# Attention by batches of head pairs over exact key ranges, with both projections put between the batches

**Trace summary.** The page is one execution under the profiler, slowest core; times in us unless marked ns, Lnnn a source line. Parts: engine busy times, 40 slices in busy tenths (PEclk is TensorE's granted clock), DMA queues, the critical chain, the costliest instruction groups (busy, mean ns, idle before and its releaser), DMA issues.

```text
span 1393.6 us, 18985 instructions
## 1 busy us (share of the span) xinstructions
PE 1280.2 (92%) x7334; PEld 910.5 (65%) x7334; DVE 641.8 (46%) x1264; ACT 538.8 (39%) x1013; POOL 89.9 (6%) x185
## 2 busy tenths in 40 slices
PE   7999898999987888999898889999899989989995
PEld 7999766744385457444597447644499987675442
DVE  5985576411264446111551445311379767751114
ACT  4554653422244333322341334322255546523221
POOL 2000332000010000000000000000000004310000
PEclk9999899899997568999999559999999999989998
DMA  7445215699831007799482115699634440185991
GB/s 289 161 173 180 86 38 196 284 364 418 368 133 49 1 30 302 307 416 421 156 258 98 42 54 226 251 414 421 288 124 175 159 174 35 62 331 228 415 420 53
DMA packets 47230, 299.68 MB, mean 215 GB/s; under 512 B 6755, under 2 KB 10019, under 8 KB 12067
## 3 DMA queue, kind: packets, MB, share of 16 engines
q1 hardware_dynamic: 44864, 291.00, 53.3%
q0 software_dynamic: 1984, 7.01, 2.0%
q10 hardware_dynamic: 290, 0.44, 0.1%
HBM read 295.81 MB, written 2.62 MB: 214 GB/s over the span
## 4 chain that ended last, share of the span: by engine, by line
PE 82%; DVE 9%; ACT 5%; issue 4%; POOL 1%; DMA 1%; ACTq 0%; POOLq 0%; DVEq 0%
PE ps L421 21%; PE ps L714 16%; PE ps L741 8%; PE ps L696 5%; PE ps L562 4%; PE ps L751 4%; PE ps L433 3%; PE ps L604 2%; PE ps L640 2%; PE ps L623 2%; PE ps L671 2%; DVE tile_lo L1153 2%; PE ps L622 2%; PE ps L661 1%; PE ps L538 1%
## 5 line engine op out<-in xcount | busy, mean ns | idle before, releaser
L421 PE MATMUL ps<-xt_parts,tile_hi 128*128 128x256 f32 x1696 | 314.9, 286 | 10.0 <-DVE tile_lo L1153 5.3
L421 PEld LDWEIGHTS ps<-xt_parts,tile_hi 128*128 128x128 f32 x1696 | 269.0, 194 | 12.8 <-issue 5.1
L853 ACT ACTIVATE tile_hi<-ring 128x1024 fp32r<-128x1024 f32 x154 | 162.9, 1061 | 245.2 <-PE ps L421 163.8
L1153 DVE TENSOR_TENSOR tile_lo<-ring,tile_hi 128x1024 fp32r<-128x1024 f32 x154 | 189.1, 1229 | 121.3 <-ACT tile_hi L853 121.1
L421 PE MATMUL ps<-xt_parts,tile_lo 128*128 128x256 f32 x848 | 241.4, 285 | 0.0
L714 PE MATMUL ps<-ring,xg 128*64 128x512 f32 x1024 | 225.4, 593 | 0.0
L714 PEld LDWEIGHTS ps<-ring,xg 128*64 128x64 f32 x1024 | 73.3, 137 | 144.3 <-issue 142.6
L421 PEld LDWEIGHTS ps<-xt_parts,tile_lo 128*128 128x128 f32 x848 | 164.3, 194 | 0.0
L1536 DVE TENSOR_TENSOR y_lo<-ps,y_hi 128x512 fp32r<-128x512 f32 x64 | 44.3, 692 | 194.6 <-ACT y_hi L1066 194.6
L741 PE MATMUL ps<-ring,hT 128*64 128x512 f32 x512 | 116.9, 598 | 3.8 <-ACT hT L1061 3.8
L562 PE MATMUL ps<-tile_hi,lhs_parts 128*128 128x512 f32 x256 | 96.2, 419 | 12.6 <-DVE x L1361 8.0
(11 more groups left out here) (244 smaller groups left out, 1832.2 us busy)
## 6 DMA issues: line engine op xcount, KB each, us to landing
ring<-in_moe_w SPq DMA_DIRECT2D x192, 1024.0 KB, 9.8
ring<-in_ssd_w_in SPq DMA_DIRECT2D x40, 1024.0 KB, 4.9
ring<-in_ssd_w_out SPq DMA_DIRECT2D x16, 1024.0 KB, 4.9
ring<-in_ca_w_in SPq DMA_DIRECT2D x12, 1024.0 KB, 11.9
ring<-in_swa_w_in SPq DMA_DIRECT2D x6, 1024.0 KB, 12.4
ring<-in_swa_w_out SPq DMA_DIRECT2D x4, 1024.0 KB, 5.0
ring<-in_ca_w_out SPq DMA_DIRECT2D x4, 1024.0 KB, 4.9
ln_gb<-in_ln_ffn_g POOLq DMA_DIRECT2D x4, 512.0 KB, 8.5
```

The lines of the kernel that those rows point to most:

```text
L421: t = pe.matmul(ps[pg % 4][:, c * T:c * T + T], w[:, c, k * P:k * P + P], xt_parts[:, part, k, :], start=i == 0 and m == 0, stop=i == KT - ...
L853: act.activation(hi, w, ACT.Copy).then_inc(S["tile_hi"], 1)
L1153: dve.tensor_tensor(lo, w, hi.bitcast(F32), ALU.subtract).then_inc(S["tile_lo"], 1)
```

**Old kernel.**

- median of three runs: 1398.12 us
- profiled execution, its own time / span: 1395.32 us / 1393.6 us
- mean granted TensorE clock: 0.918
- TensorE (PE) busy: 1280.2 us, 92% of the span
- VectorE (DVE) busy: 641.8 us, 46%
- ScalarE (ACT) busy: 538.8 us, 39%
- GpSimd (POOL) busy: 89.9 us, 6%
- chain that ended last: PE 82%, DVE 9%, ACT 5%

**Reference program.**

```python
# SWA: 16 query heads, 4 key heads, head size 64; per chunk of 64 queries a band of 2 chunks
scores = jnp.einsum("bcqhgd,bckhd->bchgqk", q, kb).astype(f32) * (Dh ** -0.5)
dist = jnp.abs((BC - 1) * CHUNK + qi - kj).astype(f32)
scores = scores - slopes[:, :, None, None] * dist
scores = jnp.where(valid[None, :, None, None, None, :], scores, -jnp.inf)
probs = jax.nn.softmax(jnp.concatenate([scores, sink], axis=-1), axis=-1)[..., :-1]
out = jnp.einsum("bchgqk,bckhd->bcqhgd", probs.astype(v.dtype), vb)
return out.reshape(b, s, H * Dh) @ w_out
...
# CA: 16 heads with keys of their own; per chunk of 64 queries all chunks up to its own (SEQ is 256)
sc = jnp.einsum("bqhd,bkhd->bhqk", qc, kc).astype(f32) * scale + bias
p = jax.nn.softmax(jnp.where(valid, sc, -jnp.inf), axis=-1)
return jnp.einsum("bhqk,bkhd->bqhd", p.astype(vc.dtype), vc)
```

**Change tried.** The work of a step is now one chunk of 64 queries for several head pairs, the even head on partitions 0 to 63 and the odd one on 64 to 127. SWA has 8 batches of 4 pairs with 64 or 128 keys; CA has 12 batches of 4 or 2 pairs with 64, 128, 192 or 256 keys, so nothing is masked. VectorE adds the bias, reduces and scales once per batch; ScalarE runs one exponential per pair. Bias tables for all heads are made ahead on GpSimd (SWA) or fetched by two transfers (CA) instead of four transfers per head. The first half of the batches needs the first 8 heads alone, so the batches start after 3 (SWA) or 4 (CA) query and key units and one half of the values. The remaining input units and the first 3 (SWA) or 4 (CA) tiles of the output projection stand between the transposes and the value matmuls of the batches. In the diff, old lines of the functions shown above are left out.

```diff
+N_FIRST = {SWA: 3, CA: 4}
+UNIT_AT = {SWA: (0, 1, 2, 5, 3, 4), CA: (0, 1, 2, 3, 8, 9, 4, 5, 6, 7, 10, 11)}
+BATCHES = {SWA: [(c, 4 * h, 4, 64 if c == 0 else P) for h in range(2) for c in range(4)],
+           CA: [(c, 4 * h + q, n, CH * (c + 1)) for h in range(2) for c, n in ((0, 4), (1, 4), (2, 2), (3, 2)) for q in range(0, 4, n)]}
+IN_STEP = {SWA: {0: (6,), 1: (7,), 2: (8, 9)}, CA: {0: (8, 9), 1: (10, 11), 2: (12, 13), 3: (14, 15)}}
+V_STEP = {SWA: {}, CA: {4: (10, 11)}}
+OUT_STEP = {SWA: {5: 0, 6: 1, 7: 2}, CA: {7: 0, 8: 1, 9: 2, 10: 3}}
...
-        bias = take(2 * SC).rearrange("p (g c) -> p g c", g=2)
-        lg = take(2 * SC).rearrange("p (g c) -> p g c", g=2)
-        pT = take(2 * SC).rearrange("p (g c) -> p g c", g=2)
-        hst = take(2 * 16).rearrange("p (g c) -> p g c", g=2)
+        v_mid = take(T)
+        hst = take(2 * 6 * 4).rearrange("p (b n k) -> p b n k", b=2, n=6)
+        nsink = take(AH // 2)
+        bias = xdt[:, 0, :].rearrange("p (c j) -> p c j", j=T)
+        lg = xdt[:, 1, 0:1024].rearrange("p (b c) -> p b c", b=2)
+        pT = xdt[:, 1, 1024:2048].rearrange("p (b c) -> p b c", b=2)
...
+        def batch(L, i):
+            c, p0, n, w = BATCHES[KINDS[L]][i]
+            return c, p0, n, w, batch0[L] + i, i % 2, 4 if 2 * i < len(BATCHES[KINDS[L]]) else 0
+        def heads_done(L, ct):
+            return batch0[L] + len(BATCHES[KINDS[L]]) // (2 if ct < 4 else 1)
...
-            def relative_bias():
-
-                sp.wait_ge(S["rev_out"], 16)
-                sp.wait_ge(S["bias_sb"], 8)
-                for h in range(AH):
-                    if h >= 2:
-                        sp.wait_ge(S["max_sb"], AH + h - 1)
-                    b = h % 2
-
-                    for q0, width, col in ((0, CH, 0), (CH, P, 0), (P, 3 * CH, P), (3 * CH, T, P)):
-                        src = bass.AP(rev_dram.tensor, h * CH * 384 + 255 - q0, [[383, CH], [1, width]])
-                        sp.dma_start(bias[q0 % P:q0 % P + CH, b, col:col + width], src).then_inc(S[f"bias_in{b}"], 16)
...
+                def v_half(n, tt):
+                    pg = pg0 + UNIT_AT[kind].index(n)
+                    if tt == 0:
+                        unit_wait(u0 + n)
+                        pe.wait_ge(S["proj_free"], pg - 3)
+                    w = unit(u0 + n, KT)
+                    for k in range(KT):
+                        t = pe.matmul(ps[pg % 4][:, tt * T:tt * T + T], xT[:, k, tt * P:tt * P + P], w[:, k, :],
+                                      start=k == 0, stop=k == KT - 1)
+                    if tt == 1:
+                        t.then_inc(S["v_ready"], 1)
+                def scores(i):
+                    c, p0, n, w, g, b, base = batch(L, i)
+                    if i >= 2:
+                        pe.wait_ge(S["max_sb"], g - 1)
+                    if i == 0:
+                        pe.wait_ge(S["proj_free"], pg0 + N_FIRST[kind])
+                    if i == n_batch // 2:
+                        pe.wait_ge(S["proj_free"], pg0 + N_IN[kind])
+                    key0 = CH * max(c - 1, 0) if kind == SWA else 0
+                    for k in range(n):
+                        kc = (p0 + k) // 2 if kind == SWA else p0 + k
+                        for e in range(2):
+                            rows = slice(DH * e, DH * e + DH)
+                            t = pe.matmul(ps[base + b][rows, k * w:k * w + w], qT[rows, p0 + k, c * CH:c * CH + CH], kT[rows, kc, key0:key0 + w],
+                                          start=True, stop=True)
+                    t.then_inc(S["s_ps"], 1)
+                def turn_p(i):
+                    c, p0, n, w, g, b, base = batch(L, i)
+                    pe.wait_ge(S["p_sb"], g + 1)
+                    if i > 0:
+                        pe.wait_ge(S["pt_sb"], g)
+                    at = 0
+                    for k in range(n):
+                        for r in range(0, w, P):
+                            rows = min(P, w - r)
+                            t = pe.transpose(ps[base + 2][0:rows, at:at + P], lg[:, b, k * w + r:k * w + r + rows], ident[:])
+                            at += P
+                    t.then_inc(S["pt_ps"], 1)
+                def pv(i):
+                    c, p0, n, w, g, b, base = batch(L, i)
+                    pe.wait_ge(S["pt_sb"], g + 1)
+                    if i > 0:
+                        pe.wait_ge(S["o_sb"], g)
+                    if i == 0:
+                        pe.wait_ge(S["proj_free"], pg0 + (4 if kind == SWA else 6))
+                    o = ps[base + 3]
+                    if kind == SWA:
+                        vw = (v[:, 0, :], v[:, 0, :], v_mid, v[:, 1, :])[c]
+                        for kv in range(2):
+                            col = DH * (p0 // 2 + kv)
+                            for e in range(2):
+                                rhs = pT[0:w, b, 256 * kv:256 * kv + 256].rearrange("r (p q) -> r p q", q=P)[:, :, DH * e:DH * e + DH]
+                                t = pe.matmul(o[DH * e:DH * e + DH, P * kv:P * kv + P], vw[0:w, col:col + DH], rhs, start=True, stop=True)
+                    else:
+                        tiles = (w + P - 1) // P
+                        for k in range(n):
+                            for r in range(tiles):
+                                rows = min(P, w - r * P)
+                                for e in range(2):
+                                    h = 2 * (p0 + k) + e
+                                    at = P * (k * tiles + r) + DH * e
+                                    t = pe.matmul(o[DH * e:DH * e + DH, CH * k:CH * k + CH], v[0:rows, r, h * DH:h * DH + DH],
+                                                  pT[0:rows, b, at:at + CH], start=r == 0, stop=r == tiles - 1)
+                    t.then_inc(S["o_ps"], 1)
...
+                for n in range(N_FIRST[kind]):
                     project_in(L, n)
+                if kind == CA:
+                    v_half(8, 0)
+                    v_half(8, 1)
+                v_half(5 if kind == SWA else 9, 0)
                 scores(0)
+                v_half(5 if kind == SWA else 9, 1)
+                for i in range(n_batch):
+                    if i + 1 < n_batch:
+                        scores(i + 1)
+                    turn_p(i)
+                    for t in IN_STEP[kind].get(i, ()):
+                        in_tile(L, t // 2, t % 2, pg0 + UNIT_AT[kind].index(t // 2))
+                    for n in V_STEP[kind].get(i, ()):
+                        v_half(n, 0)
+                        v_half(n, 1)
+                    if i in OUT_STEP[kind]:
+                        operands(OUT_STEP[kind][i])
+                        out_part(OUT_STEP[kind][i], 0)
+                        out_part(OUT_STEP[kind][i], 1).then_inc(S["tile_used"], 1)
+                    pv(i)
+                for ct in range(len(OUT_STEP[kind]), 6):
+                    operands(ct)
+                    out_part(ct, 0)
+                    out_part(ct, 1).then_inc(S["tile_used"], 1)
+                for ct in (6, 7):
+                    operands(ct)
+                    t = out_part(ct, 0)
+                t.then_inc(S["o_tt0"], 1)
+                for ct in (6, 7):
+                    out_part(ct, 1).then_inc(S["tile_used"], 1)
...
+                def exponentials(i):
+                    c, p0, n, w, g, b, base = batch(L, i)
+                    act.wait_ge(S["max_sb"], g + 1)
+                    if kind == SWA:
+                        act.activation(hst[:, b, 3, 0:n], hst[:, b, 2, 0:n], ACT.Exp)
+                    for k in range(n):
+                        ins = act.activation(lg[:, b, k * w:k * w + w], lg[:, b, k * w:k * w + w], ACT.Exp, bias=hst[:, b, 1, k:k + 1],
+                                             accum_out=hst[:, b, 4, k:k + 1])
+                    ins.then_inc(S["exp_sb"], 1)
+                def take_p(i):
+                    c, p0, n, w, g, b, base = batch(L, i)
+                    act.wait_ge(S["pt_ps"], g + 1)
+                    if i >= 2:
+                        act.wait_ge(S["o_ps"], g - 1)
+                    src = ps[base + 2]
+                    if w == 192:
+                        both = (pT[:, b, :].rearrange("r (k a q) -> r k a q", k=2, a=2), src[:, :].rearrange("r (k a q) -> r k a q", k=2, a=2))
+                        act.activation(both[0][:, :, 0, :], both[1][:, :, 0, :], ACT.Copy)
+                        ins = act.activation(both[0][0:CH, :, 1, :], both[1][0:CH, :, 1, :], ACT.Copy)
+                    else:
+                        rows = min(w, P)
+                        ins = act.activation(pT[0:rows, b, :], src[0:rows, :], ACT.Copy)
+                    ins.then_inc(S["pt_sb"], 1)
+                def take_o(i):
+                    c, p0, n, w, g, b, base = batch(L, i)
+                    act.wait_ge(S["o_ps"], g + 1)
+                    act.activation(oT[:, p0:p0 + n, c * CH:c * CH + CH], ps[base + 3][:, 0:n * CH].rearrange("p (k q) -> p k q", q=CH),
```

(187 more changed lines are left out.)

103 lines of the change are left out of this document (14 added, 89 removed).

**Forecast.** The prediction took the chain over VectorE and ScalarE to pace the attention. SWA 49 us less and CA 31 make 80; less 18 leaves 62 us, so 1336 us, range 1303 to 1368 us.

**Outcome.** New time over old: 0.9444, so faster.

The changed kernel takes 1320.38 us (median of 4 runs, 1317.78 to 1322.57) against 1397.92 us for the kernel before: a ratio of 0.9444, with a 95% interval of 0.9417 to 0.9472. That is 77.5 us less. The profiled execution took 1318.21 us, with a span of 1316.1 us.

What follows compares the result with a forecast made beforehand.

Steps and rivals of the forecast that it cites:

- Neither TensorE's work nor its clock sets the pace of the attention: Both attention stretches: nothing saturated; the chain from scores over VectorE and ScalarE back to the transposes sets the pace.
- The sum of the two mixers: SWA and CA mixers: 49 us less and 31 us less, together 80 us, before any deduction.
- SWA, loop of the attention: SWA attention: 8 batches of some 6.5 us, one tile split included, take 52 us where 73 stood, besides projection work.
- the four exponentials: ScalarE in each SWA batch: four exponentials of 395 + 190 ns, counted within some 6.5 us per batch.
- SWA, part behind the loop: SWA output projection: three output tiles of 2.8 us move between the batches, and about 8 us of low clock go.
- The 8 us: SWA output projection: the low clock that lasted into it goes, saving about 8 us.
- The part ahead of the loop: SWA input projection: four split tiles of 2.8 us each move from here to between the batches.
- value units between the batches: CA fill: one value unit of 6.7 us counted, within 40 us of fill beside the 12 batches.
- The attention matmuls at full clock: Slow-side case: some 31 + 44 us of attention work in SWA and CA would run at half speed.
- 20 us of TensorE work put between the SWA batches: SWA fill: 4 x 2.8 + 3 x 2.8 = 20 us of projection work hidden in the batches' waits.
- The 18 us taken off for a falling clock and for in-order waits: Both mixers: 18 us off the 80 for batches without fill and engines waiting in order behind another's tile, leaving 62.
- The case feared for the slow side: Interleaved stream doesn't lift the clock: 135 us more against a gain of 80, about 1435 us; slower at 0.04.

**Why the prediction held, and what in it was off.**

The prediction was 1336 us with a range of 1303 to 1368 us; 1320.38 us was measured, inside the range, with a gain of 77.5 us where 62 were forecast.

**The main cause.** The attention was paced by a round trip between VectorE (bias and maximum), ScalarE (exponentials) and VectorE again (scaling), and the batches make these trips fewer and their columns less. With the batches alone, both projections left where they were, the kernel took 1342.93 us against 1395.55 us: 52.6 of the 77.5 us. Putting the projections between the batches gives the remaining 25 us. Halving the SWA batches again, same columns in twice the trips, stretched their loop from 36.8 to 49.1 us. A third part is read from the trace alone: in the kernel before, three heads of each layer waited 4.7 us (SWA) or 5.0 us (CA) for their exponentials, where the others waited 1.1 to 1.8 us, because ScalarE first had to copy the outputs of the four heads before. That is some 10 us a layer of the 52.6 us, and the prediction, which counts only the trips, does not name it.

**"Neither TensorE's work nor its clock sets the pace of the attention": right in the main.** With filler matmuls, whose results nobody reads, in the kernel before, the clock in the SWA attention rose from 0.52 to 0.98 and the kernel gained 7.4 us of 1395.55. Only the long waits, whose way leads through TensorE, shrank clearly, from 4.7 to 3.5 us.

**The sum of the two mixers: close, and in part by luck.** Forecast were 49 us less for SWA and 31 for CA; measured were 146.60 to 98.90 = 47.7 us and 181.60 to 150.70 = 30.9 us. Parts of it were off and cancelled:

- SWA, loop of the attention: from 69.8 to 44.8 us, 25 us shorter where 73 - 52 = 21 were forecast. A SWA batch was put at 6.5 us, one tile split included; batches with a tile split come every 5.76 us. The mis-sized term is the four exponentials, taken as 395 + 190 ns each, 2.3 us. The read of the sum runs while the next exponential has begun; they step by 0.38 us, and VectorE waits 1.8 us for all four. Without a tile split a batch takes 4.63 us.
- SWA, part behind the loop: from 38.1 to 29.4 us, 8.7 us shorter where three output tiles (8.4) and 8 us for the end of the low clock were forecast. The 8 us are the mis-sized term. In the kernel before, the low clock lasted from 505.38 to 511.0 us of the output projection, where three matmuls took 1.28 us in place of 0.68: by these figures it cost about 2.6 us. The part ahead of the loop is 14.0 us shorter, where the forecast has 11.2 for four tiles.
- CA: the sum has 6.7 us for value units between the batches, the price of one, but the change puts two there, 14 us. With both, its own sum gives 75 + 47 - 84 = 38 us. What brought it back to 31 is a wait that it didn't have: the first value unit is used after the fourth unit, but was loaded after the eighth, and TensorE stood 6.6 us for it. With the loads in the order of use the CA mixer fell from 150.70 to 143.90 us, 37.7 us less than before the change, and the kernel took 1311.29 us.
- The attention matmuls at full clock were put at 31 us for SWA and 44 for CA. The groups of the changed kernel add up to 20.6 us and 32.5 us. These two terms stand in the case for the slow side alone, not in the 62 us.

**What the projections between the batches cost.** Each projection tile is first split into two parts, and half of that work (1.22 us) runs on VectorE, which is in the loop. With the batches alone the SWA loop took 36.8 us, with the projections between them 44.8 us: 8.0 us more, 6.1 of them five splits of 1.22 us. So of 20 us of TensorE work put between the SWA batches, the mixer got 110.70 - 98.90 = 11.8 us shorter. The forecast had counted this work, with one split in each of the 8 batches.

**The 18 us taken off for a falling clock and for in-order waits: the step that failed.** The two mixers together were 78.6 us shorter where 80 were forecast before this deduction. Both effects exist, but are small or already inside the two sums. The clock was 0.97 and 0.95 over the two mixers, and in single windows of 10 us it fell to 0.72 in SWA and to 0.71 in CA. With the batches alone and the clock at 0.88 the kernel was only 7.8 us slower than with the same batches and filler that held it at 1.00 and 0.99. VectorE waited 11.8 us behind the two value units in CA. The 18 us had no row behind them. The case feared for the slow side, a low clock under the whole interleaved stream, did not come about: the clock was 0.92 over the SWA loop and 0.98 over the CA loop. Its 1435 us also don't follow from its terms, as 1398 - 80 + 135 is 1453.

**What to carry to other kernels.**

When a loop bounces between engines, write down one trip as the sum of what is strictly in turn, and make the trips fewer and each of them wider (512 columns here), before looking for work to hide in the waits: here that was 52.6 of 77.5 us. Look at every trip and not only at the mean: after every fourth head one was nearly twice as long (7.0 us against 3.6 to 3.9). Work moved into the waits is only free if none of its preparation runs on the engines of the loop, and if a piece isn't longer than the wait. And when the order of use changes, change the order of the loads with it: here that was another 6.8 us.

**What the runs showed of the hardware.**

- Records of ScalarE overlap: four exponentials with sums, 0.39 + 0.18 us each by their records, step by 0.38 us.
- Matmuls of 64 rows by 64 columns for an even and an odd head, on different halves of partitions, take less time than their columns. In the changed kernel's trace 16 records of 128 columns (8 f32 matmuls of the kernel) start within 0.8 us:

```profile
L598 PE MATMUL ps<-arena x16: 269/269/320, 431.5 to 432.3; 64*64 64x128 f32 x16
```

Their single starts come in eight pairs, 7 ns within a pair and 0.109 us from pair to pair. In the kernel before, 48 f32 records of 256 columns over the full array took 10 us (740 to 750 us), 0.104 us for 128 columns. So a pair takes about the time of one. An overlap of the two heads explains it: where a head stands alone, as in the kernel before with filler, the two records of its matmul start 0.2 us apart (453.92 and 454.13 us). The Trainium skill, TensorE: Matmul & The Clock Gate, section Part 3: Packing small matmuls, says that small matmuls on different tiles of the array run concurrently. By that rule, the trace agrees, with a gain of about 2.
- One unit of 1 MB was on the critical chain for 15.6 us, in a stretch with DMA share 1.02 at 373 GB/s, in which the table of the relative bias is also written and read. The changed kernel's chain, and its windows from 660 to 680 us:

```profile
654.93 15.63 DMA ring<-in_ca_w_in
```

```profile
660.00:670.00 10.00, 4.00 (x34) 3.79 (x32) 3.11 (x3) 2.60 (x3) 2.50 (x4) 0.95 1.02 373
670.00:680.00 10.00, 9.40 (x32) 7.84 (x33) 0.00 (x0) 0.00 (x0) 0.00 (x0) 0.71 0.98 290
```

TensorE's clock, 1.00 ahead of this, is 0.95 in the window with most of the wait and 0.71 in the 10 us behind it. With the loads in the order of use no such dip is there, and the CA mixer's clock is 0.98 in place of 0.95.
